# RG-LRU/HGRN2 blocks: the convolution input's product goes to the third PSUM pair instead of the first

### What does this kernel compute?

```python
for l in range(DEPTH):                       # DEPTH = 2
    u = rmsnorm(h, ln1_g[l])
    proj = u @ w_in[l]                       # 1024 x 2720
    (c_q, c_kv, k_rope, lru_x, lru_gate, sb_q, sb_k, sb_v,
     hg_q, hg_f, hg_i, hg_g) = jnp.split(proj, split_points, axis=-1)
    y_b = rglru_mixer(lru_x, lru_gate, ...)  # causal conv of width 4 on lru_x, gates, linear recurrence, gelu(gate)
    y_d = hgrn2_mixer(hg_q, hg_f, hg_i, hg_g, ...)   # gated recurrence in chunks, forget gates from hg_f
    ...
    h = h + concat(norm(y_a), norm(y_b), norm(y_c), y_d) @ w_out[l]
    u = rmsnorm(h, ln2_g[l])
    h = h + (silu(u @ w_ffn_gate[l]) * (u @ w_ffn_up[l])) @ w_ffn_down[l]
return rmsnorm(h, final_norm_g)
```

### What was edited?

The product of the convolution input (job 2) is written to pair 2 and read from there, and no longer waits for the read of pair 0. Job 4 waits for one read of pair 0 and for the read of pair 2, where levels 0 and 2 are written from then on. The later waits on pair 0 count one read less.

```diff
-                    pe.wait_ge(bank_free[0], 1)
-                    project_slot(pe, 2, 2, 0, ahead=3)
+                    project_slot(pe, 2, 2, 2, ahead=3)
                     pe.wait_ge(bank_free[1], 1)
                     project_slot(pe, 3, 3, 1, ahead=3)
-                    pe.wait_ge(bank_free[0], 2)
+                    pe.wait_ge(bank_free[0], 1)
+                    pe.wait_ge(bank_free[2], 1)
                     project_slot(pe, 4, 4, 0, levels_0_1, ahead=3)
                     pe.wait_ge(bank_free[1], 2)
                     project_slot(pe, 5, 5, 1, levels_2_3, ahead=3)
 
                     pe.wait_ge(qk_ready, 1)
-                    pe.wait_ge(bank_free[0], 3)
+                    pe.wait_ge(bank_free[0], 2)
...
-                    act.wait_ge(bank_free[0], 3)
+                    act.wait_ge(bank_free[0], 2)
                     act.wait_ge(conv_step, 4)
                     nc.scalar.activation(XP[:, 0:S], bG[:, :], ACT.Sigmoid).then_inc(silu_th, 1)
...
-                    read(0, XP[:, 3:3 + S])
+                    read(2, XP[:, 3:3 + S])
                     slot_lo(4)
                     level_keys(0)
                     level_keys(1)
-                    dve.wait_ge(bank_free[0], 2)
+                    dve.wait_ge(bank_free[2], 1)
```

### Where does the old version spend its time?

One profiled execution on the slowest core, in us unless ns is written; L12 is line 12 of the kernel. 1 busy time (PEld: TensorE's weight loads), 2 busy tenths in 40 slices (PEclk: granted clock), 3 DMA queues, 4 the chain that ended last, 5 costly groups with the idle time before them and its releaser, 6 DMA issues. The chain is left out here.

```text
span 2602.6 us, 32235 instructions
## 1 busy us (share of the span) xinstructions
PE 2509.0 (96%) x12772; PEld 1985.3 (76%) x12772; DVE 1656.1 (64%) x1765; ACT 948.9 (36%) x1380; POOL 973.8 (37%) x547
## 2 busy tenths in 40 slices
PE   7999998999999999999999999989999999999998
PEld 5777775677788888888877777666778888888887
DVE  7777359546866666655667763785586656666554
ACT  6254147533433333100234341765243333321003
POOL 2000340335655556433520013221556555644333
PEclk8999999999999999999999999999999999999999
DMA  5110210032222222522220111001322222225221
GB/s 179 33 42 9 57 29 1 1 116 95 76 86 81 89 81 73 210 97 98 98 66 9 50 31 40 17 2 43 120 73 90 81 90 81 81 87 197 97 98 65
DMA packets 208295, 193.24 MB, mean 74 GB/s; under 512 B 31249, under 2 KB 180881, under 8 KB 208146
## 3 DMA queue, kind: packets, MB, share of 16 engines
q1 hardware_dynamic: 208146, 191.17, 22.6%
HBM read 147.11 MB, written 44.04 MB: 73 GB/s over the span
## 5 line engine op out<-in xcount | busy, mean ns | idle before, releaser
L2126 DVE TENSOR_TENSOR h<-ps,h 128x1024 f32<-128x1024 f32 x176 | 214.6, 1223 | 195.9 <-PE ps L228 194.0
L228 PE MATMUL ps<-u_hi,w_hi 128*128 128x512 f32 x896 | 296.6, 413 | 27.7 <-DVE f L872 13.3
L1971 POOL TENSOR_TENSOR w_a<-w_raw,w_a 128x512 fp32r<-128x512 f32 x110 | 177.9, 1625 | 350.3 <-ACT w_a L1961 350.3
L228 PE MATMUL ps<-u_lo,w_hi 128*128 128x512 f32 x896 | 280.3, 394 | 0.0
L228 PE MATMUL ps<-u_hi,w_lo 128*128 128x512 f32 x896 | 280.2, 394 | 0.0
L2007 PE MATMUL ps<-u_b,w_a 128*128 128x512 f32 x1056 | 253.9, 389 | 0.0
L211 POOL TENSOR_TENSOR w_hi<-w_raw,ones 128x1024 fp32r<-128x1024 f32 (+1 forms) x37 | 69.8, 1885 | 483.2 <-DMA w_raw<-w_in 230.8
L2007 PE MATMUL ps<-u_t,w_s 128*128 128x512 f32 x1056 | 246.9, 389 | 0.0
L2007 PEld LDWEIGHTS ps<-u_b,w_a 128*128 128x128 f32 x1056 | 198.5, 188 | 41.3
L2007 PEld LDWEIGHTS ps<-u_t,w_s 128*128 128x128 f32 x1056 | 197.9, 188 | 41.8 <-POOL w_s L1971 0.6
L228 PEld LDWEIGHTS ps<-u_hi,w_hi 128*128 128x128 f32 x896 | 164.4, 191 | 73.1 <-issue 24.0
(11 more groups left out here) (378 smaller groups left out, 4897.7 us busy)
## 6 DMA issues: line engine op xcount, KB each, us to landing
w_raw<-w_gate SPq DMA_DIRECT2D x44, 512.0 KB, 3.7
w_raw<-w_up SPq DMA_DIRECT2D x44, 512.0 KB, 4.8
hidden_spill<-hidden_gate SPq DMA_DIRECT2D x44, 512.0 KB, 2.6
w_raw<-w_down SPq DMA_DIRECT2D x44, 512.0 KB, 4.4
hidden_back<-hidden_spill SPq DMA_DIRECT2D x44, 512.0 KB, 4.1
w_raw<-w_in SPq DMA_DIRECT2D x42, 512.0 KB, 3.8
h_spill<-h SPq DMA_DIRECT2D x32, 512.0 KB, 4.5
h<-h_spill SPq DMA_DIRECT2D x32, 512.0 KB, 7.6
```

What stands on the lines that cost most here:

```text
L228: last = nc.tensor.matmul(ps[:, bank0 + half, :], a, b[:, half * HALF:(half + 1) * HALF], start=(k == order[0] and n == 0), stop=(k == ord ...
L1971: nc.gpsimd.tensor_tensor(lo, src, hi.bitcast(F32), ALU.subtract).then_inc(w_lo, 1)
L2126: nc.vector.tensor_tensor(wide(h[:, m, :]), pair(p), wide(h[:, m, :]), ALU.add)\
```

### How long did it take before?

| quantity | value |
|---|---|
| time, median of 3 runs | 2605.26 us (2604.53 to 2608.19) |
| profiled execution, its own time | 2604.51 us |
| profiled execution, span | 2602.6 us |
| mean granted TensorE clock | 0.989 of full speed |
| TensorE busy | 2509.0 us (96%), 12772 matmuls |
| VectorE busy | 1656.1 us (64%) |
| ScalarE busy | 948.9 us (36%) |
| GpSimd busy | 973.8 us (37%) |

### What did the forecast say?

TensorE was taken to set the time in the four RG-LRU/HGRN2 blocks. 4 x 1.28 = 5.1 us off 2605.26 gave 2600.1 us; with 0.3 us allowed for the clock, 2599.8 us was predicted, within 2596.8 and 2602.4 us.

### Did it help?

Run time stayed within half a per cent, down by 0.34%.

The changed kernel takes 2596.71 us (median of 7 runs, 2595.63 to 2599.27) against 2605.26 us before. The ratio is 0.9966 with a 95% interval of 0.9957 to 0.9976: a gain of 8.6 us, which by the interval lies between 6 and 11 us. The profiled execution of the changed kernel took 2598.71 us itself, among the longer of the seven, so the two traces are only 5.7 us apart in span (2602.6 and 2596.9 us).

The account below looks back on a forecast made before the run.

Parts of the forecast that it names:

- TensorE is the bound at the block starts and only the wait for the read goes, not the barrier: Starts of the four RG-LRU/HGRN2 blocks: first product starts with VectorE's first read, saving 1.28 us each, 5.1 us in all.
- The added wait for the read of the third pair costs nothing: Job 4's wait for the read of pair 2: VectorE done by 76.2 us, TensorE at level 0 only at 79.3; 0 us.
- The gain passes through to the end of the block: Before the states VectorE waits 2.14 us for TensorE, so it and the block's end can come 1.28 us earlier too.
- The slow stretch at the starts likely stays, with 0.3 us allowed for it: After the 2.30 us gap matmul pairs still take 1.06 us for a while; 0.3 us allowed for some of this vanishing.
- The rival, that the slow stretch would cover more work and halve the gain, to 2602.7 us: Every block: TensorE starts earlier, but 1.3 us more of its work runs slow; about 2602.7 us, no chance of its own given.

### Why the prediction came out too high

The main cause of the gain of 8.6 us (ratio 0.9966, 0.9957 to 0.9976) is that TensorE no longer waits for VectorE's first read at the start of the four RG-LRU/HGRN2 blocks. That is worth its own length, 5.4 us, and some 3 us more because TensorE then runs less time at half clock (mean granted clock over all executions 0.9901 against 0.9877). With only that wait put back, and the product still in the third PSUM pair, the kernel took 2605.83 us against 2606.09 before: nothing was left of the gain. A slow stretch, in what follows, is 3.4 us in which TensorE runs at 1.2 instead of 2.4 GHz; its number at a block's start is worked out from the mean granted clock of the block's first 12 us.

**TensorE is the bound at the block starts and only the wait for the read goes, not the barrier: right.** The forecast took 1.28 us for each block. In traces where no slow stretch fell into a block it takes 104.54 us with the wait and 103.20 without it, 1.34 us less; four blocks make 5.4 us against the 5.1 forecast. TensorE's idle time at the fourth block's start fell from 3.62 to 2.30 us, as was read from the attention block's start.

**The added wait for the read of the third pair costs nothing: right.** VectorE finished that read at 71.5 us in the first block and the keys of the first two score levels at 76.1, while TensorE came to them at 78.1.

**The gain passes through to the end of the block: right.** VectorE's wait for TensorE before the states was 2.14 us before and after, so it moved with TensorE.

**The slow stretch at the starts likely stays, with 0.3 us allowed for it: this step failed.** The term was sized too small: 0.3 us were allowed, and beside the 5.4 us of the start 3.2 of the 8.6 us are left. It rested on one place where TensorE had idled 2.30 us and still slowed down, and so treated as nearly fixed what in fact differs from run to run. In two traces each, the eight starts with the wait had 7 slow stretches, the eight without it had 4; eight are few, and this count is only an indication. One of them costs a block 1.6 us (104.84 against 103.24 us, fourth and first block of one trace of the changed kernel). By that count the change saves 1.5 of them in a run, 2.4 us. The run that isolates this part kept the wait and let TensorE do four matmuls of no use in it: no product started earlier, three of four starts had no slow stretch, and the kernel took 2602.39 us against 2606.09, ratio 0.9984 (0.9975 to 0.9993), so 3.7 us faster, between 2 and 6.5 by the interval. 5.4 + 3.7 = 9.1 us, or 5.4 + 2.4 = 7.8 by the count; measured were 8.6 and, again, 8.9. A third estimate gives 2.4 us too: among 21 executions of the unchanged kernel 0.001 of mean granted clock went with 1 us, and the change raised that clock by 0.0024. The other direction agrees: with the start 1.22 us later still in each of the four blocks, 4.9 us in sum, the kernel lost 7.7 us (5 to 11.5 by the interval) and the starts had 5 slow stretches. The mean granted clock follows the idle time in the same order: 0.9866 with the longer wait, 0.9877 before, 0.9895 with the gap filled, 0.9901 and 0.9900 with the change.

The Trainium skill, page "TensorE: Matmul & The Clock Gate", section "Part 1: The HAM clock gate", gives TensorE two clocks, 1.2 and 2.4 GHz, and says of a kernel's start that how many matmuls run at the low one varies from run to run of one kernel. The traces show such a variation also in the middle of a kernel: two traces of the same changed kernel have 3 and 1 slow stretches at its four starts, and its times spread from 2595.63 to 2599.27 us.

**The rival, that the slow stretch would cover more work and halve the gain, to 2602.7 us: wrong in sign.** The clock gave time back. The range was misplaced with it: its upper end, 2602.4 us, did not even hold this rival, and its lower end, 2596.8 us, held a gain of 8.5 us, where 8.6 us were gained. The measured 2596.71 us is 0.1 us outside, and the same kernel timed again took 2597.19 us, so that on which side of this end a median falls is chance. That the clock's term was sized several times too small is not.

What the traces can't settle is the exact share: the 3.2 us that are left of 8.6 beside 5.4 are uncertain by 2 us or more, as the interval of the gain is 6 to 11 us, and the clock's part was 2.4, 2.4 and 3.7 us in three ways of sizing it. Which condition decides whether a given gap is followed by a slow stretch stays open. The two profiled executions, 5.7 us apart in span, show next to nothing of the clock's part: their mean granted clock is 0.989 both times, as the changed kernel's was one of its longer executions. In them the third, fourth and first block gained 1.37, 1.43 and 2.29 us, the time from the second block's first read to the third's 1.11 us, the start of the trace to the first read 0.10 us, while the rest after the fourth block took 0.6 us longer.

### What carries over to other kernels?

Where TensorE is the bound, price an idle gap of a few microseconds at its length plus the share of a slow stretch that may follow it: here 1.28 us a block were worth about 2.2 (a quarter of 8.6). Look at the granted clock behind each gap in more than one execution before calling that share fixed or nought, and widen the range on the gaining side when a gap shrinks. Where a gap can't be removed, matmuls of no use in it can still pay: here they brought 3.7 us (2 to 6.5) for sixteen matmuls.

### What was not expected of the hardware?

- A gap of the same length is not always followed by a slow stretch. After 2.83 us idle the third block had none in the kernel before and one in the kernel with the wait put back; after about 2.3 us idle the fourth block had one in both traces of the changed kernel and none with the gap filled; after 1.55 us idle, at the third block of three traces, there was none.
- The cost of a slow stretch is quite constant, 1.5 to 1.6 us in a block of 103 to 105 us, and two together cost 2.6 us, in a block whose clock was already at half when TensorE's idle gap ended (its first pair of matmuls took 1.22 us, against 0.73 us at the second block's start, where the gap ended at full clock).
- Four matmuls of 128x512 took 1.17 us at full clock and fitted in the 1.28 us of the wait, so that the blocks with them were as long as those without them and without a slow stretch: 104.54 against 104.53 us. Where the clock fell among them they took 1.69 us and held up the first product by 0.2 us.
